# Four of the modulation weight blocks move from TensorE to GpSimd in a two-layer, two-block transformer

## What was changed

Blocks 32 to 35 go to GpSimd as well. It works on them during the first FFN, as soon as the input's part of `X` is free. TensorE does 32 blocks with `fill` in place of 36: two fewer in `ffn1` of layer 0, one more in `ffn1` of layer 1, three fewer in `ffn2` of layer 1. It gets a fourth `row_sums`, in the down projection of the first FFN (place 18), which collects in the first group of PSUM rows, so `ada_columns(0)` has one more pair of matmuls, and the last group of columns shrinks from 12 blocks to 8.

```diff
-ADA_AT = {("ffn1", 0): (2, 4, 6, 7, 8, 9, 10), ("ffn2", 0): (1, 3, 5, 7, 9, 10),
-          ("ffn1", 1): (1, 3, 5, 7, 9), ("ffn2", 1): (0, 1, 2, 4, 5, 6, 7, 8)}
-SUMS_AT = {("ffn1", 0): {},
+ADA_AT = {("ffn1", 0): (2, 4, 6, 8, 10), ("ffn2", 0): (1, 3, 5, 7, 9, 10),
+          ("ffn1", 1): (1, 3, 5, 7, 9, 10), ("ffn2", 1): (0, 2, 4, 6, 8)}
+SUMS_AT = {("ffn1", 0): {18: 32},
            ("ffn2", 0): {13: 36},
            ("ffn1", 1): {4: 40, 18: 44}, ("ffn2", 1): {}}
...
-                n = 12
+                n = (12, 12, 8)[g]
...
-                if g == 1:
-                    a, n = 36, 3
+                if g < 2:
+                    a, n = ((32, 1), (36, 3))[g]
...
-                    m = mm(ps[7][32 * i:32 * i + 32, 256:512], ones_strip((a - 36) // 4), row_sum(a + i),
+                    m = mm(ps[7][32 * i:32 * i + 32, 256:512], ones_strip((a - 36) // 4 if a >= 36 else 0), row_sum(a + i),
                            False, False)
...
-                if f + 2 < 36:
+                if f + 2 < 32:
                     act.dma_start(ada_buf(f), a["w_ada"][f + 2]).then_inc(*ada_in[f % 2].tick(f + 2))
-                if f % 12 == 11:
+                if f in (11, 23, 31):
...
-                    if f >= 40:
+                    if f >= 36:
                         pool.wait_ge(*product["row sums", f // 4 * 4 - 1])
...
+            pool.wait_ge(*product["tokens", 3])
+            pool.wait_ge(*x_low[("ffn1", 0), "x", 7])
+            sum_rows(range(32, 36))
             for l in range(DEPTH):
                 pool.wait_ge(*cleared["u", 0] if l else cleared["ones"])
-                if l:
-                    pool.wait_ge(*product["row sums", 47])
+                pool.wait_ge(*product["row sums", 47 if l else 35])
```

## The computation

```python
def ada_chunks(cvec, w, b):
    m = jax.nn.silu(cvec) @ w + b
    return jnp.split(m[..., None, :], 6, axis=-1)

def first_block(x, ...):
    for l in range(DEPTH):                                        # DEPTH = 2
        x = x + 0.5 * swiglu(rms_norm(x, ffn1_norm[l]), ffn1_gate[l], ffn1_up[l], ffn1_down[l])
        ...                                                       # mixer
        x = x + 0.5 * swiglu(rms_norm(x, ffn2_norm[l]), ffn2_gate[l], ffn2_up[l], ffn2_down[l])
    return rms_norm(x, final_norm)

def second_block(x, c, ctx, c_ctx, w_ada, b_ada, ...):
    for layer in range(DEPTH):
        sh_m, sc_m, gt_m, sh_f, sc_f, gt_f = ada_chunks(c, w_ada[layer], b_ada[layer])
        csh_m, csc_m, cgt_m, csh_f, csc_f, cgt_f = ada_chunks(c_ctx, w_ada[layer], b_ada[layer])
        ...
```

## Baseline

| | before |
|---|---|
| median of 3 runs | 1947.19 us (1946.58 to 1947.76) |
| the profiled execution's own time | 1947.76 us |
| its span in the profile | 1945.9 us |
| TensorE (PE) busy | 1904.0 us, 98% |
| VectorE (DVE) busy | 1288.2 us, 66% |
| ScalarE (ACT) busy | 921.6 us, 47% |
| GpSimd (POOL) busy | 252.2 us, 13% |
| chain that ended last | PE 91%, DVE 5%, ACT 3%, issue 1% |
| HBM read | 317.72 MB |

### Profiler output for the unedited kernel

How to read it: one execution, slowest core, us unless ns; L and a number is a source line. 1 busy time by engine, 2 the same in 40 slices (tenths; PEclk the granted TensorE clock), 3 DMA queues, 4 the chain that set the end, 5 groups by cost and what they waited for, 6 DMA issues and landing times.

```text
span 1945.9 us, 28598 instructions
## 1 busy us (share of the span) xinstructions
PE 1904.0 (98%) x11826; PEld 1625.7 (84%) x11826; DVE 1288.2 (66%) x1670; ACT 921.6 (47%) x1299; POOL 252.2 (13%) x174
## 2 busy tenths in 40 slices
PE   7999999999999999999999999999999999989998
PEld 6888969888888888888889878988888889679997
DVE  5776796776677768776764464765554367757774
ACT  5334565334433455643464265533343255755553
POOL 0000007743757300000000110000000000000000
PEclk9999999999999999999999999999999999999999
DMA  7676436776577642776442311322223223024452
GB/s 278 238 273 226 184 128 243 268 257 250 204 266 256 235 173 88 267 277 238 152 173 87 108 45 66 109 87 108 87 87 108 90 84 119 13 87 174 174 195 87
DMA packets 46065, 320.62 MB, mean 165 GB/s; under 512 B 5232, under 2 KB 5360, under 8 KB 7920
## 3 DMA queue, kind: packets, MB, share of 16 engines
q1 hardware_dynamic: 39024, 270.09, 38.6%
q10 hardware_dynamic: 5184, 36.11, 4.8%
q0 software_dynamic: 1728, 12.58, 1.7%
HBM read 317.72 MB, written 1.05 MB: 164 GB/s over the span
## 4 chain that ended last, share of the span: by engine, by line
PE 91%; DVE 5%; ACT 3%; issue 1%; DMA 0%; DVEq 0%; ACTq 0%
PE ps L550 88%; DVE s_wl L1929 1%; PE ps L912 1%; ACT s_wh L1267 1%; DVE s_big L2220 1%; PE ps L769 0%; PE ps L746 0%; PE ps L874 0%; DVE s_st L2159 0%; ACT s_big L1437 0%; DVE s_tmp L2449 0%; DVE s_tmp L2028 0%; DVE ps L2153 0%; DVE s_X L2425 0%; DMA s_X<-in_x 0%
## 5 line engine op out<-in xcount | busy, mean ns | idle before, releaser
L550 PE MATMUL ps<-s_xx,s_wh 128*128 128x512 f32 (+1 forms) x3328 | 898.7, 348 | 11.3 <-DVE s_wl L1999 10.1
L1929 DVE TENSOR_TENSOR s_wl<-s_raw,s_wh 128x2048 fp32r<-128x2048 f32 x213 | 493.2, 2317 | 291.7 <-ACT s_wh L1267 291.5
L550 PE MATMUL ps<-s_xx,s_wl 128*128 128x256 f32 (+1 forms) x2208 | 670.6, 304 | 0.4 <-DVE s_xx L2452 0.4
L550 PEld LDWEIGHTS ps<-s_xx,s_wh 128*128 128x128 f32 x3328 | 579.9, 190 | 103.9 <-DVE s_wl L1999 10.4
L1267 ACT ACTIVATE s_wh<-s_raw 128x2048 fp32r<-128x2048 f32 x213 | 403.9, 1906 | 114.3 <-PE ps L550 110.9
L550 PEld LDWEIGHTS ps<-s_xx,s_wl 128*128 128x128 f32 x2208 | 419.5, 190 | 19.7 <-issue 3.2
L550 PE MATMUL ps<-s_wh,s_hl 128*128 128x512 f32 (+1 forms) x608 | 232.6, 383 | 0.9 <-DVE s_hl L2021 0.5
L550 PE MATMUL ps<-s_wh,s_hh 128*128 128x512 f32 (+1 forms) x608 | 230.0, 378 | 0.0
L550 PE MATMUL ps<-s_wl,s_hh 128*128 128x512 f32 (+1 forms) x608 | 229.9, 378 | 0.0
L550 PE MATMUL ps<-s_wh,s_xx 128*128 128x256 f32 x928 | 179.4, 287 | 0.0
L1381 ACT ACTIVATE s_tmp<-s_tmp 128x512 f32<-128x512 f32 x44 | 27.8, 632 | 297.3 <-DVE s_tmp L2046 297.3
(11 more groups left out here) (241 smaller groups left out, 1877.1 us busy)
## 6 DMA issues: line engine op xcount, KB each, us to landing
s_raw<-in_ffn_down SPq DMA_DIRECT2D x44, 1024.0 KB, 4.7
s_raw<-in_w_up SPq DMA_DIRECT2D x44, 1024.0 KB, 4.7
s_raw<-in_ffn_gate SPq DMA_DIRECT2D x43, 1024.0 KB, 4.9
s_raw<-in_ffn_up SPq DMA_DIRECT2D x43, 1024.0 KB, 4.8
s_big<-in_w_ada ACTq DMA_DIRECT2D x34, 1024.0 KB, 5.0
s_raw<-in_w_down SPq DMA_DIRECT2D x22, 1024.0 KB, 4.8
s_raw<-in_w_in SPq DMA_DIRECT2D x18, 1024.0 KB, 4.8
s_X<-in_w_ada POOLq DMA_DIRECT2D x12, 1024.0 KB, 6.6
```

What stands on the lines that cost most here:

```text
L550: return pe.matmul(o, lhsT, rhs, start=start, stop=stop, skip_group_check=True)
L1929: dve.tensor_tensor(wide(wl, u), raw[:, u % SLOTS, :].rearrange("p (k n) -> p k n", k=8), f32(wide(wh, u)), SUB).then_inc(*w_low.tick(u))
```

## Expected

The prediction took TensorE to bound the kernel: -4.0 us for blocks, +0.6 for row sums and +0.3 for columns gave -3.1, or -2.1 with one block lost; with +0.4 for stretching it forecast 1945.4 us, range 1943.0 to 1949.0 us.

## Timing with the edit

Run time went up by 0.6%.

The kernel became slower: 1958.57 us (median of four runs, 1957.49 to 1961.08) against 1947.12 us, a ratio of 1.006 with a 95% interval of 1.0043 to 1.0078. The prediction was 1945.4 us, with a range of 1943.0 to 1949.0 us.

A forecast was written before the change was run, and what follows sets the result against it.

The forecast's parts named there:

- TensorE bounds the kernel where the change acts, up to 127 us of the first FFN: Where the change acts, TensorE is busy 98% of the span; layer 0's first FFN chain runs through it to 127.3 us.
- Four blocks off TensorE bring 4.0 us, of which one block in the first FFN is lost: 3.0 us: Four blocks of about 1.0 us leave TensorE, -4.0 us; in the first FFN, step 9's may not count, losing up to 1.0.
- The row sums and the columns cost 0.9 us: On TensorE, one more group of four row-sum matmuls costs +0.6 us and one more pair of column matmuls +0.3 us.
- VectorE's operations may stretch beside GpSimd; 0.4 us: In the first FFN, GpSimd's multiplies may stretch VectorE's operations, showing just behind 127 us; allowed +0.4 us.
- The 4 MB are only loaded earlier: The four blocks' 4 MB are only loaded earlier, by another queue; no time was added for it.
- If GpSimd holds VectorE up so that TensorE waits all through the first FFN: 1951.5 us: First FFN: held-up VectorE splits make TensorE wait for weights, some 6 us lost, 0.2% slower; over 0.2% slower had chance 0.10.

## Afterwards

### Why the prediction was wrong

**What happened.** GpSimd's arithmetic on the four blocks stretched VectorE's operations in the first FFN by 8.3 us in sum (101.62 us busy, against 93.32 us in the same 104 operations with no work on GpSimd). All of it reached that FFN's down projection, which started 129.9 us behind the FFN's first matmul in place of 121.5, since a loop of VectorE and ScalarE sets the time there. About half of the stretch fell on the rotary angles' operations (4.1 us), the rest on the other operations with two inputs in SBUF. With the loads alone the kernel took 1948.06 us, with the arithmetic alone 1958.16 us, with neither 1948.48 us; after the change it took 1958.57 us, and before it 1947.1 to 1948.8 us. So the arithmetic is the main cause.

**Shown by VectorE's idle time.** VectorE's stretch from the end of the entry (28.1 us) to the start of the first down projection, in the kernel before, after the change, with no work on GpSimd, and with GpSimd's start put off behind the rotary angles (the stretch, its length, busy us and instructions, granted clock, DMA share, GB/s):

```profile
28.10:149.68 121.58, 93.77 (x105) 1.00 0.72 263
```

```profile
28.10:157.54 129.44, 101.62 (x104) 1.00 0.71 264
```

```profile
28.10:149.23 121.13, 93.32 (x104) 1.00 0.69 247
```

```profile
28.10:151.67 123.57, 95.76 (x104) 0.99 0.71 263
```

Length less busy time is 27.81, 27.82, 27.81 and 27.81 us. It is 27.80 to 27.83 us in the four other kernels as well: with the loads alone, the arithmetic alone, memsets in place of the arithmetic, and some of the angles' operations cut to 2 columns. The idle time does not change, so every microsecond of VectorE's work moves the end by a microsecond, before the change too. What this idle time is, the waits of VectorE tell, 28 to 149.68 us of the kernel before:

```profile
DVE s_wl L1929 <- ACT s_wh L1267: 26.0, 11, 2.5
```

In each of 11 steps VectorE waits up to 2.5 us for ScalarE's copy, and no wait for TensorE is listed.

The steps of the prediction, one by one:

- *TensorE bounds the kernel where the change acts, up to 127 us of the first FFN.* Wrong, and the root of the error. The chain of waits gave TensorE 99 us in one piece there, and TensorE did run without a gap; but VectorE ran behind it all along at a pace that nothing of TensorE set. When the two met at 149.68 us, TensorE waited 0.4 us. That small wait was the only one, and it hid that VectorE had no slack. In the fourth FFN, where the other three blocks left, TensorE did set the time: 3.6 us were saved there.
- *Four blocks off TensorE bring 4.0 us, of which one block in the first FFN is lost: 3.0 us.* Near in size: three blocks out of the fourth FFN brought 3.6 us and one block into the third cost 1.0, so 2.6 us. The two out of the first brought nothing: with no work on GpSimd that FFN took 121.47 us up to its down projection, 121.48 before. Both were lost there, not one.
- *The row sums and the columns cost 0.9 us.* About right: the row sums took 0.57 us, and the second FFN, in which the columns with the extra pair of matmuls stand, 0.4 us more.
- *VectorE's operations may stretch beside GpSimd; 0.4 us.* This is the term that was mis-sized: 8.3 us. That the two engines hold each other up was guessed rightly from GpSimd's multiplies (1555 ns in the mean, 915 at best), but priced as if it could show only in the last 22 us before the down projection. It acted over all of GpSimd's 92 us there (38 to 130 us), some 2 us for each block. The terms as stated add up to 1945.5 us, not 1945.4; that changes nothing.
- *The 4 MB are only loaded earlier.* Right: with the loads alone the ratio to before is 1.0000.
- *If GpSimd holds VectorE up so that TensorE waits all through the first FFN: 1951.5 us.* This is nearest to what came, and what came was larger: besides the 8.3 us, TensorE's wait of 3.6 us was followed by a fall of its clock, with 0.90 and 0.93 granted in two stretches of 10 us, 1.7 us more. TensorE waited, though, for banks of PSUM (the memory that takes its sums) that VectorE's reductions free, and not for weights. Any time slower by over 0.2% had a chance of one in ten, and 1951.5 us lay outside the range.

The same GpSimd work had been beside the second and third FFN all along and was free there: TensorE was busy in every microsecond from 340 to 500 us and from 550 to 700 us before the change. That made it look free in the first FFN too. The first FFN differs in that VectorE has the rotary angles to do as well, 5.8 us of work before the change; that this makes the difference was not shown. Putting GpSimd's start off until the angles were done shortened the way to the down projection to 124.9 us, still 3.5 us more than before the change, and did not move the kernel's end (1958.71 us): GpSimd then held up the row sums by 3.7 us, and the clock fell to 0.70 and 0.83 in stretches of 10 us around the two waits.

The section "Who interferes with whom" of the page "SBUF — State Buffer" of the Trainium skill says that VectorE and GpSimd share one pair of SBUF ports, that a VectorE instruction with two SBUF inputs contends with a GpSimd instruction that reads SBUF and not with one that only writes, that `tensor_scalar` can enter two-port modes in which it contends with GpSimd, and that `tensor_reduce` never does on this chip. The traces agree in the last three: beside reads the split took 2435 ns in the mean, beside writes alone 2290 as before; a `tensor_scalar` of the angles took 3011 ns beside writes in place of 294; the reduction stayed at 680 to 684 ns. That the cause is a shared pair of ports no run here shows.

What stays open: the timed runs after the change are 2 to 5 us longer than the profiled one, at a granted clock lower by one or two thousandths. One thousandth of it over 1956 us is 2 us, so by this estimate that is 2 to 4 us, but where the clock fell was not traced.

### What to carry to other kernels

Before work is moved to a free engine, ask of each engine that it may slow whether it ever waits for the engine that you relieve; an engine that idles a fifth of the time but only inside its own loop has no slack, and the chain of waits can hide it behind one long piece of the busy engine. Take the idle time of such a loop in two kernels: if it stays the same (here to 0.03 us) while the stretch grows, the busy time is the price. And work that is free beside one stage need not be free beside another: size it in the stage where it is put.

### What the runs showed of the hardware

- GpSimd's arithmetic on one 1 MB block (8 multiplies and 4 additions) cost VectorE about 2 us of stretch in the first FFN (8.3 us for four). Cutting 3.5 us from VectorE's angle operations gave back only 1.2 us: the splits beside them took 2555 ns in place of 2374, and two neighbours over 1300 ns in place of 485 and 417.
- Memsets on GpSimd, which read nothing, left VectorE's two-input operations at 2290 and 693 ns but stretched one-input operations of 294 ns to as much as 3011 ns: that one ended just behind the last of the memsets that ran back to back beside it. They cost 4.6 us up to the first FFN's down projection (126.1 against 121.5 us).
- A wait of TensorE can cost more than its length: around and behind a wait of 3.6 us the granted clock was 0.90 and 0.93 in two stretches of 10 us, and 0.70 in one around a wait of 5.5 us, with full speed being 2.4 GHz; behind waits of 2.44 and 2.2 us, in the kernels without GpSimd's work and with its arithmetic alone, it stayed at 1.00, but behind one of 2.45 us, in the kernel with the memsets, it was 0.83, so the length of the wait alone does not tell.
